# Moving-operand tiles at a pitch of 1152 bytes instead of 1056, in a one-layer decoder step

## Chip, cores and metric

One core of one Trainium2 chip. The metric is the device time of the program in microseconds. Before the change it is 1457.02 us, the median of three runs (1456.97 to 1458.39).

## What is computed

One layer of a hybrid decoder trunk for a prompt of 256 tokens and 8 sample tokens of one step each, 264 columns together, D_MODEL = 2048, all in fp32:

```python
ada = c @ w_ada + b_ada                       # six vectors per sequence: sh1, sc1, g1, sh2, sc2, g2
u   = x * (1 + sc1) + sh1
z_pool, x_conv, B, C, gate_p, gate_c = split(u @ w_in)          # 2048 x 8192
mix = (sigmoid(gate_p) * pool(z_pool) @ w_pool_up + sigmoid(gate_c) * (B * dwconv3(C * x_conv)) @ w_conv_up) @ w_o
x   = LN1(alpha * x + g1 * mix)
u2  = x * (1 + sc2) + sh2
x   = LN2(alpha * x + g2 * (square(relu(u2 @ w_ff1 + b_ff1)) @ w_ff2 + b_ff2))
```

The outputs are x for prompt and samples and the new states of the pooling and convolution branches. There are nine sequences (the prompt and eight samples), so every entry of ada is a column of nine values per feature.

## The kernel before

Activations are kept transposed: features on the 128 partitions, the 264 tokens in the free dimension, one tile of 128 features x 264 tokens (1056 bytes a partition) after the other. Each matrix product is done with high and low parts: `three` (lines 1590 to 1595) makes for every block of 128 x 128 weights three matmuls in the fp32r form, high weights by high activations (line 1593), high weights by low activations (line 1594), low weights by high activations (line 1595), all into one of four banks of the tensor `main`. The weights are the stationary operand and the activations the moving one, and every matmul comes with a weight load.

The moving operands lie in two buffers of 32 tiles each, which follow one another in SBUF. Uf (as fp32r: U, with M and Mf over its last eight tiles and on into the next buffer) holds u, u2, the pooled and mixed values; PB (as fp32r: H) holds projections, then the high and low parts of the squared ReLU. In U the low part of tile c of a group of four is four tiles behind the high one (KC = 4); in H it is 16 tiles behind. All starts follow from the pitch: tile t starts t * 1056 bytes into its buffer, and the buffers themselves start on a multiple of 128.

Weights come in units of 2048 elements a partition (1 MB). SyncE loads them into one of four slots of `raw`, in an order written out by hand, ACT writes the high part into w_hi (line 715), DVE the low part into w_lo (`lo_part`, line 1005), and TensorE uses them (`unit`, lines 1605 to 1619): 4 output tiles m by 4 chunks c by 3 = 48 matmuls. A slice of weights for (c, m) starts c * 2048 + m * 512 bytes into its slot. In most units m is the outer loop and c the inner one. In the first 14 units of the input projection, which have half the rows and twice the columns (`half_unit`), c takes two values: tiles 0 and 1 (low parts 4 and 5) in the first seven units, tiles 2 and 3 (low parts 6 and 7) in the others. In the first unit of every ff1 block (`first_chunks`) c is the outer loop, since u2 comes tile by tile: 12 matmuls in a row read tile c and tile 4 + c only.

Between the units TensorE computes ada. The stationary operand is a slice of 32 columns of c_t, of which nine are the sequences and the others zeros (c_t is 41 columns a chunk wide), and the moving one are rows of w_ada, for which idle parts of Uf, PB, G and `ada_raw` serve as landing room, taken as flat stretches of eight tiles. Results stand as rows in the PSUM tensors ps_ada, ps_adat and ps_a. DVE turns them with a transpose of 32 x 32 blocks into `ada_row` and adds the bias into `ada`: `turn_first` and `take_two` (lines 1102 to 1109) at the start, `take_group` (lines 1008 to 1018) three times for shift and scale of the first norm, `take_section` (lines 1020 to 1028) four times for GA1, SH2, SC2, GA2, each 16 tiles of 9 columns. The first `take_group` stands on DVE between the last split of half units and the split of unit 15.

At the end of the kernel small tables serve the last norm: POOL prepares `row_r` by way of `row_hi` (which lies over ada_row) and zeroes `stat_r` (over c_t) at lines 666 to 669, DVE and POOL write stat_r, and TensorE multiplies it with row_r (line 2029), 512 columns at a time; row_r begins on a multiple of 128 bytes. The means of the norms are plain fp32 matmuls of 264 columns (lines 1946 to 1956).

Of the kernel before, what the change touches and what calls it, by code (L numbers as in the profile page):

```python
# [23 lines left out]
F32 = mybir.dt.float32  # L24
F32R = mybir.dt.float32r
ALU = mybir.AluOpType
# [69 lines left out]
C_AT = SEQS  # L96
# [24 lines left out]
def build_layer(nc, a, o):  # L121
    with ExitStack() as ctx:
# [43 lines left out]
        mask = sb("mask", [P, 4])  # L166
        rcol = sb("rcol", [P, 2])
# [3 lines left out]
        hist = Uf[:, 24:32, :].rearrange("p t n -> p (t n)")  # L171
        x_rows = Uf[:, 8:24, :].rearrange("p t n -> p (t n)")[:, 0:2 * D].rearrange("p (k n) -> p k n", k=2)
# [8 lines left out]
        def quad_slot(spare, k):  # L181
            t = slice(spare, spare + 8) if k else slice(0, 8)
            return Uf[:, t, :].rearrange("p t n -> p (t n)")[:, 0:US]

        slots = ada_raw[:, :, :].rearrange("p s (c n) -> p s c n", c=KC)
        first_ada = [[eight_tiles(PB, 8 * u) for u in range(ADA_UNITS)],
                     [slots[:, 0], slots[:, 1], eight_tiles(G, 16), eight_tiles(G, 24)]]

        zs = PB[:, 28:32, :].rearrange("p t n -> p (t n)")
# [52 lines left out]
        section_ready = sem("section_ready")  # L242
# [57 lines left out]
        def eight_flat(w, t):  # L300
            return w[:, t:t + 8, :].rearrange("p t n -> p (t n)")[:, 0:US]

        gap_slot = [ada_raw[:, 0, :], ada_raw[:, 1, :], eight_flat(Uf, 0), eight_flat(Uf, 16),
                    eight_flat(PB, 8), eight_flat(PB, 16), eight_flat(PB, 24), eight_flat(PB, 0)]
# [260 lines left out]
        def _(pool):  # L565
            nc.gpsimd.memset(c_t[:, :, :], 0.0).then_inc(zeroed, 1)
# [72 lines left out]
            sc2, sh2, ga2 = ada[:, SC2:SC2 + NT, :], ada[:, SH2:SH2 + NT, :], ada[:, GA2:GA2 + NT, :]  # L639
# [27 lines left out]
            nc.gpsimd.memset(stat_r.bitcast(F32), 0.0)  # L667
            pool.drain().then_inc(stat_zero, 1)
            pool.wait_ge(stat_zero, 1)
# [6 lines left out]
            nc.gpsimd.memset(sum_x, 0.0).then_inc(sum_zeroed, 1)  # L676

# [32 lines left out]
        def _(act):  # L710
# [204 lines left out]
            def scale_u2(t):  # L915
                nc.scalar.activation(Uf[:, t + t // 4 * 4 + 4, 0:PROMPT], G[:, t, 0:PROMPT], ACT.Identity,
                                     bias=ada[:, SH2 + t, 0:1], scale=ada[:, SC2 + t, 0:1])
# [80 lines left out]
        def _(dve):  # L998
# [20 lines left out]

            def take_section(i):  # L1020

                dve.wait_ge(ada_used, section_used(i))
                nc.vector.transpose(ada_row[:, :], section_bank[i][:, :])
                dve.drain()
                tile = SECTIONS[i]
                bias = vec[:, tile + V_BADA:tile + V_BADA + NT].unsqueeze(2).to_broadcast([P, NT, SEQS])
                turned = ada_row[:, :].rearrange("p (t s) -> p t s", s=BLOCK)[:, :, 0:SEQS]
                tt(ada[:, tile:tile + NT, :], turned, bias, ALU.add).then_inc(section_ready, 1)
# [32 lines left out]
            cp(c_t[:, :, C_AT:C_AT + SEQS], ps_adat[:, 0:NT * SEQS].rearrange("p (t s) -> p t s", t=NT)).then_inc(c_t_ready, 1)  # L1061
# [57 lines left out]
            def take_second():  # L1119
                dve.wait_ge(first_rows, 2)  # L1120
                turn_first(ps_ada, 8, 4).then_inc(row_copied, 1)
                dve.drain()
                take_two(SH1 + 2, 8)
                take_two(SC1 + 2, 10).then_inc(ada_ready, 1)
# [6 lines left out]
            def take_first_scale():  # L1131
                dve.wait_ge(scale_rows, 1)
                turn_first(ps_scale, 4, 2)
                dve.drain()
                take_two(SC1, 4).then_inc(scale_ready, 1)
# [3 lines left out]
            def take_first_shift():  # L1139
                dve.wait_ge(first_rows, 1)  # L1140
                turn_first(ps_ada, 6, 2).then_inc(row_copied, 1)
                dve.drain()
                take_two(SH1, 6).then_inc(ada_ready, 1)
# [311 lines left out]
            for n in range(3):  # L1455
                for j in range(4):
                    lo_part((j + 1) % RAW, n * 4 + U_WO + j + 1)
                add_gated(n * 4 + U_WO + 3, n * 4, GA1)
# [7 lines left out]
            last_gated(15 + U_WO, GA1)  # L1466
# [3 lines left out]
            def sample_u2():  # L1470
# [5 lines left out]
                sc, sh = (ada[:, v:v + NT, 1:SEQS].rearrange("p (c e) n -> p c e n", e=KC) for v in (SC2, SH2))  # L1476
# [46 lines left out]
            def ff_quarter(q, first=False, last=False):  # L1523
# [18 lines left out]
                for i in range(4):  # L1542
                    for j in range(4):
                        if j == 2:
                            if last and i == 3:
                                last_gated(q * 32 + U_FF + 31, GA2)
# [559 lines left out]
```

## Time and profile before

| | before |
|---|---|
| median of three runs | 1457.02 us |
| the profiled execution | 1457.35 us |
| its span, first to last instruction | 1455.4 us |
| mean granted TensorE clock | 0.998 |
| TensorE busy | 99% of the span |
| chain that ended last | TensorE 96%, DVE 2%, DMA 1% |
| DMA, mean | 237 GB/s |

The profiled execution's time is 1.95 us more than its span; it stands 0.33 us above the median of the runs. In the profile PE is TensorE's matmul and PEld its weight load, DVE VectorE, ACT ScalarE, POOL GpSimd, SP SyncE. Matmuls are pipelined: the time of one from start to end is longer than the distance from one start to the next, and that distance is what they cost in a row. `L1593` is line 1593 of the kernel; `main<-U,w_hi` names output and inputs.

### The profile page before, as it was taken

What the parts mean: (1) busy time and instruction counts of PE and PEld (TensorE: products, weight loads), DVE (VectorE), ACT (ScalarE), POOL (GpSimd) and SP (SyncE); (2) the same over time, 40 slices, a digit from 0 to 9 for tenths busy, and PEclk for the clock granted to TensorE, in tenths of its full rate; (3) what the DMA queues carried; (4) which work ended last, traced back from release to release, by engine and by line L of the source; (5) the groups of instructions that cost most, each with busy time, mean ns of one, the idle gap of its engine ahead of it and who ended that gap; (6) DMA issues with size and microseconds to landing.
All of it is one profiled execution on the core that took longest, in us unless ns stands there. A gap on an engine that the chain in (4) does not pass through costs nothing.

```text
span 1455.4 us, 28268 instructions
## 1 busy us (share of the span) xinstructions
PE 1438.6 (99%) x12268; PEld 1370.0 (94%) x12268; DVE 853.0 (59%) x1036; ACT 528.3 (36%) x380; POOL 102.5 (7%) x102
## 2 busy tenths in 40 slices
PE   7999999999999999999999999999999999999998
PEld 6999999998889889897899999999999999999997
DVE  4777666565688656459754545454445544454557
ACT  2333322323335232225534333443334433343435
POOL 1000000000440000000060000000000000000800
PEclk9999999999999999999999999999999999999999
DMA  9988888887886786886765555655556545655541
GB/s 318 382 296 281 300 324 306 308 325 270 328 311 253 279 329 244 338 298 240 248 204 186 189 173 176 180 189 177 175 180 187 179 174 180 187 180 173 182 165 61
DMA packets 150529, 344.71 MB, mean 237 GB/s; under 512 B 6452, under 2 KB 17240, under 8 KB 142105
## 3 DMA queue, kind: packets, MB, share of 16 engines
q1 hardware_dynamic: 148642, 340.36, 68.1%
q0 software_dynamic: 896, 2.36, 0.5%
q8 instruction: 61, 1.00, 0.3%
q10 hardware_dynamic: 912, 0.85, 0.2%
q14 instruction: 18, 0.15, 0.0%
HBM read 341.24 MB, written 2.79 MB: 236 GB/s over the span
## 4 chain that ended last, share of the span: by engine, by line
PE 96%; DVE 2%; DMA 1%; ACT 0%; issue 0%; SPq 0%; DVEq 0%; ACTq 0%
PE main L1593 30%; PE main L1594 30%; PE main L1595 30%; PE ps_ada L1711 1%; PE ps_adat L1711 1%; PE ps_adat L1757 1%; PE ps_a L1711 1%; DMA PB<-in_w_ada 1%; PE ps_ada L1757 1%; DVE w_lo L1005 0%; PE ps_ada L1662 0%; SPq L439 0%; DVE G L1452 0%; PE ps_ada L1649 0%; ACT w_hi L715 0%
## 5 line engine op out<-in xcount | busy, mean ns | idle before, releaser
L715 ACT ACTIVATE w_hi<-raw 128x2048 fp32r<-128x2048 f32 (+1 forms) x227 | 429.7, 1894 | 884.5 <-PE main L1595 871.6
L1005 DVE TENSOR_TENSOR w_lo<-raw,w_hi 128x2048 fp32r<-128x2048 f32 (+1 forms) x212 | 483.3, 2280 | 451.2 <-ACT w_hi L715 450.6
L1593 PE MATMUL main<-U,w_hi 128*128 128x264 f32 x2318 | 660.9, 285 | 3.0 <-issue 1.3
L1595 PE MATMUL main<-U,w_lo 128*128 128x264 f32 x2318 | 658.1, 284 | 0.0
L1594 PE MATMUL main<-U,w_hi 128*128 128x264 f32 x2190 | 619.6, 283 | 0.0
L1593 PEld LDWEIGHTS main<-U,w_hi 128*128 128x128 f32 x2318 | 435.6, 188 | 25.8 <-issue 22.2
L1595 PEld LDWEIGHTS main<-U,w_lo 128*128 128x128 f32 x2318 | 435.0, 188 | 0.0
L1594 PEld LDWEIGHTS main<-U,w_hi 128*128 128x128 f32 x2190 | 411.6, 188 | 0.0
L1593 PE MATMUL main<-H,w_hi 128*128 128x264 f32 x1280 | 364.8, 285 | 0.0
L1595 PE MATMUL main<-H,w_lo 128*128 128x264 f32 x1280 | 362.2, 283 | 0.0
L1594 PE MATMUL main<-H,w_hi 128*128 128x264 f32 x1152 | 327.3, 284 | 0.0
L1593 PEld LDWEIGHTS main<-H,w_hi 128*128 128x128 f32 x1280 | 240.8, 188 | 3.5 <-issue 3.4
L1595 PEld LDWEIGHTS main<-H,w_lo 128*128 128x128 f32 x1280 | 240.4, 188 | 0.0
L1594 PEld LDWEIGHTS main<-H,w_hi 128*128 128x128 f32 x1152 | 216.7, 188 | 0.1
L1594 PE MATMUL main<-M,w_hi 128*128 128x264 f32 x256 | 72.8, 284 | 0.0
L1236 DVE TENSOR_TENSOR PB<-main,PB 128x264 f32<-128x264 f32 x96 | 38.3, 427 | 32.8 <-PE main L1595 32.7
L1236 DVE TENSOR_TENSOR G<-main,G 128x264 f32<-128x264 f32 x96 | 37.6, 427 | 27.2 <-PE main L1595 27.1
L1594 PEld LDWEIGHTS main<-M,w_hi 128*128 128x128 f32 x256 | 48.2, 188 | 0.1
L676 POOL MEMSET Uf<- 128x528 f32 x1 | 0.5, 543 | 594.4 <-PE main L1595 594.4
L1098 DVE TENSOR_TENSOR w_lo<-raw,w_hi 128x512 fp32r<-128x512 f32 x60 | 40.7, 682 | 0.5 <-ACT w_hi L715 0.5
L1352 DVE SCALAR_TENSOR_TENSOR X<-main,ada,X 128x256 f32<-128x256 f32 x72 | 34.1, 480 | 2.4 <-PE main L1595 1.4
L592 POOL TENSOR_TENSOR Uf<-Uf 128x2040 f32<-128x2040 f32 (+3 forms) x4 | 9.4, 2360 | 336.6 <-ACT Uf L817 336.2
(280 smaller groups left out, 636.7 us busy)
## 6 DMA issues: line engine op xcount, KB each, us to landing
raw<-in_w_ff SPq DMA_DIRECT2D x128, 1024.0 KB, 5.2
raw<-in_w_in SPq DMA_DIRECT2D x63, 1024.0 KB, 9.4
ada_raw<-in_w_ada SPq DMA_DIRECT2D x48, 1024.0 KB, 6.6
ada_raw<-in_w_ada SPq DMA_DIRECT2D x36, 512.0 KB, 6.4
raw<-in_w_o SPq DMA_DIRECT2D x16, 1024.0 KB, 9.7
Uf<-in_w_ada SPq DMA_DIRECT2D x10, 1024.0 KB, 10.6
Uf<-in_w_ada SPq DMA_DIRECT2D x16, 512.0 KB, 7.6
raw<-in_w_pool_up SPq DMA_DIRECT2D x8, 1024.0 KB, 9.3
```

The source lines that it names most:

```text
L592: g_tt(dst[:, first:PT, step:PROMPT], src[:, first:PT, step:PROMPT], src[:, first:PT, 0:PROMPT - step], ALU.add)
L676: nc.gpsimd.memset(sum_x, 0.0).then_inc(sum_zeroed, 1)
L715: nc.scalar.activation(w_hi[:, s % HL, 0:size], raw[:, s, 0:size], ACT.Copy).then_inc(hi_ready, 1)
L1005: tt(w_lo[:, s % HL, 0:size], raw[:, s, 0:size], w_hi[:, s % HL, 0:size].bitcast(F32), ALU.subtract).then_inc(unit_split, 1)
L1098: tt(lo, r, hi.bitcast(F32), ALU.subtract).then_inc(lo_pieces, 1)
L1236: tt(dst, bank[m][:, 0:TOK], dst, ALU.add).then_inc(psum_free, 1)
L1352: stt(xt, bank[m][:, 0:PROMPT], gt[:, 0:1], xt, ALU.mult, ALU.add)
L1593: mm(out, wh, x_hi, start=start, stop=False)
L1594: mm(out, wh, x_lo, start=False, stop=False)
L1595: return mm(out, wl, x_hi, start=False, stop=stop)
L1711: r = mm(section_bank[i][BLOCK * j:BLOCK * j + BLOCK, :], c_t[:, k, C_AT:C_AT + BLOCK], blocks[:, j], start=k == 0, stop=k == NT - 1)
L1757: r = mm(group_bank[t][BLOCK * j:BLOCK * j + BLOCK, 0:GROUP_COLS], c_t[:, 2 * n + c, C_AT:C_AT + BLOCK], blocks[:, c, j], start=n == 0 and ...
```

## The change

The tiles of both buffers get a pitch of TILE = 288 elements, 1152 bytes, of which 264 are used as before, so that every tile starts on a multiple of 128 bytes. The buffers become u_all and p_all; Uf, U, PB, H, M and Mf are views of the first 264 elements of each tile. Flat stretches for landing room are taken from the whole buffers.

The 64 tiles need 6144 bytes a partition more. They come from tables: ada keeps four sections instead of six (SH2 and SC2 are put where SH1 and SC1 were), c_t is packed to 9 columns a chunk (a stationary slice of 32 columns then holds the next chunks' columns behind its own nine), ada_row shrinks from 512 to 128 elements, so that a group is turned in two steps and a section in four, mask and rcol move into the unused end of the last tile of p_all, and stat_r and row_hi move into tiles 16 and 17 of u_all. Zeroing stat_r moves behind the last read of U by ff1.

The diff, cut to what bears on the above:

```diff
+TILE = 288
+ADA_GA1, ADA_SH2, ADA_SC2, ADA_GA2 = 2 * NT, 0, NT, 3 * NT
+SECTION_AT = (ADA_GA1, ADA_SH2, ADA_SC2, ADA_GA2)
...
-        Uf = sb("Uf", [P, 2 * NT, TOK])
-        U = overlay("U", [P, 2 * NT, TOK], F32R, at_u)
-        M = overlay("M", [P, NT, TOK], F32R, at_u + MIX_LO * TOK * 4)
-        Mf = overlay("Mf", [P, NT, TOK], F32, at_u + MIX_LO * TOK * 4)
+        u_all = sb("u_all", [P, 2 * NT, TILE])
+        at_m = at_u + MIX_LO * TILE * 4
         at_p = here()
-        assert at_p == at_u + 2 * NT * TOK * 4
-        PB = sb("PB", [P, 2 * NT, TOK])
-        H = overlay("H", [P, 2 * NT, TOK], F32R, at_p)
+        assert at_u % 128 == 0 and at_p == at_u + 2 * NT * TILE * 4
+        p_all = sb("p_all", [P, 2 * NT, TILE])
+        Uf, PB = u_all[:, :, 0:TOK], p_all[:, :, 0:TOK]
+        U = overlay("U", [P, 2 * NT, TILE], F32R, at_u)[:, :, 0:TOK]
+        H = overlay("H", [P, 2 * NT, TILE], F32R, at_p)[:, :, 0:TOK]
+        M, Mf = (overlay(name, [P, NT, TILE], dt, at_m)[:, :, 0:TOK] for name, dt in (("M", F32R), ("Mf", F32)))
...
-        ada = sb("ada", [P, 6 * NT, SEQS])
-        at_c = here()
-        c_t = sb("c_t", [P, NT, C_AT + 32])
-        at_row = here()
-        ada_row = sb("ada_row", [P, UC])
+        ada = sb("ada", [P, 4 * NT, SEQS])
+        c_t = sb("c_t", [P, (NT - 1) * SEQS + BLOCK])
+        ada_row = sb("ada_row", [P, KC * BLOCK])
...
-        mask = sb("mask", [P, 4])
-        rcol = sb("rcol", [P, 2])
+        spare = p_all[:, 2 * NT - 1, TOK:TILE]
+        mask, rcol = spare[:, 0:4], spare[:, 4:6]
...
-        row_hi = overlay("row_hi", [P, UC], F32R, at_row)[0:ROWS, :]
+        row_hi = overlay("row_hi", [P, UC], F32R, at_u + (NT + 1) * TILE * 4)[0:ROWS, :]
-        stat_r = overlay("stat_r", [P, PROMPT], F32R, at_c)[0:ROWS, :]
+        stat_r = overlay("stat_r", [P, PROMPT], F32R, at_u + NT * TILE * 4)[0:ROWS, :]
...
+        def c_chunk(k):
+            return c_t[:, SEQS * k:SEQS * k + BLOCK]
...
             pool.wait_ge(part_done, done(U_FF + 3 * 32 + 15))
             nc.gpsimd.memset(sum_x, 0.0).then_inc(sum_zeroed, 1)
+            nc.gpsimd.memset(stat_r.bitcast(F32), 0.0)
+            pool.drain().then_inc(stat_zero, 1)
...
+            def turn_four(bank, col, tile, to):
+                dve.drain()
+                nc.vector.transpose(ada_row[:, :], bank[:, col:col + KC * BLOCK])
+                dve.drain()
+                bias = vec[:, tile + V_BADA:tile + V_BADA + MT].unsqueeze(2).to_broadcast([P, MT, SEQS])
+                turned = ada_row[:, :].rearrange("p (t s) -> p t s", s=BLOCK)[:, :, 0:SEQS]
+                return tt(ada[:, to:to + MT, :], turned, bias, ALU.add)
+
             def take_group(t):
                 dve.wait_ge(ada_used, group_used(t))
-                nc.vector.transpose(ada_row[:, 0:GROUP_COLS], group_bank[t][:, 0:GROUP_COLS])
-                dve.drain()
-                turned = ada_row[:, 0:GROUP_COLS].rearrange("p (h t s) -> p h t s", h=2, s=BLOCK)
                 for h in range(2):
                     tile = h * NT + t * MT
-                    bias = vec[:, tile + V_BADA:tile + V_BADA + MT].unsqueeze(2).to_broadcast([P, MT, SEQS])
-                    r = tt(ada[:, tile:tile + MT, :], turned[:, h, :, 0:SEQS], bias, ALU.add)
+                    r = turn_four(group_bank[t], h * KC * BLOCK, tile, tile)
                 r.then_inc(ada_ready, 1)

             def take_section(i):
                 dve.wait_ge(ada_used, section_used(i))
-                nc.vector.transpose(ada_row[:, :], section_bank[i][:, :])
-                dve.drain()
...
+                for c in range(KC):
+                    r = turn_four(section_bank[i], c * KC * BLOCK, SECTIONS[i] + c * MT, SECTION_AT[i] + c * MT)
+                r.then_inc(section_ready, 1)
```

## Rows read from the trace of the kernel before

**Rows 1.** The page: the span, and busy time and instructions of each engine.

```profile
span 1455.4 us, 28268 instructions
...
PE 1438.6 (99%) x12268; PEld 1370.0 (94%) x12268; DVE 853.0 (59%) x1036; ACT 528.3 (36%) x380; POOL 102.5 (7%) x102
```

**Rows 2.** Windows, 712 to 1430 us: busy us and count per engine, PEclk, DMA share, GB/s.

```profile
712.00:1430.00 718.00, 718.00 (x5917) 717.93 (x5916) 374.08 (x353) 271.62 (x158) 54.50 (x48) 1.00 0.55 177
```

**Rows 3.** Groups by line and form, PE: count, busy us, mean ns, idle before.

```profile
L1593 PE MATMUL main<-U,w_hi 128*128 128x264 f32 x2318 | 660.9, 285 | 3.0 <-issue 1.3 <-DVE w_lo L1005 1.0 <-DVE w_lo L1300 0.5
L1595 PE MATMUL main<-U,w_lo 128*128 128x264 f32 x2318 | 658.1, 284 | 0.0
L1594 PE MATMUL main<-U,w_hi 128*128 128x264 f32 x2190 | 619.6, 283 | 0.0
L1593 PE MATMUL main<-H,w_hi 128*128 128x264 f32 x1280 | 364.8, 285 | 0.0
L1595 PE MATMUL main<-H,w_lo 128*128 128x264 f32 x1280 | 362.2, 283 | 0.0
L1594 PE MATMUL main<-H,w_hi 128*128 128x264 f32 x1152 | 327.3, 284 | 0.0
L1594 PE MATMUL main<-M,w_hi 128*128 128x264 f32 x256 | 72.8, 284 | 0.0
```

**Rows 4.** Timeline, PE: start us, length us; five starts, 12 matmuls apart, lines 1593 to 1595.

```profile
740.41 0.28 PE L1593 MATMUL main<-U,w_hi 128*128 128x264 f32 x1
...
741.87 0.28 PE L1593 MATMUL main<-U,w_hi 128*128 128x264 f32 x1
...
743.34 0.28 PE L1593 MATMUL main<-U,w_hi 128*128 128x264 f32 x1
...
744.80 0.28 PE L1593 MATMUL main<-U,w_hi 128*128 128x264 f32 x1
...
746.27 0.28 PE L1593 MATMUL main<-U,w_hi 128*128 128x264 f32 x1
```

**Rows 5.** Timeline, PE: two starts that lie three matmuls apart.

```profile
709.10 0.28 PE L1593 MATMUL main<-U,w_hi 128*128 128x264 f32 x1
...
709.45 0.28 PE L1593 MATMUL main<-U,w_hi 128*128 128x264 f32 x1
```

**Rows 6.** Timeline, PE: starts 72 matmuls apart, then starts 36 matmuls apart.

```profile
47.39 0.28 PE L1593 MATMUL main<-U,w_hi 128*128 128x264 f32 x1
...
56.11 0.28 PE L1593 MATMUL main<-U,w_hi 128*128 128x264 f32 x1
...
118.90 0.29 PE L1593 MATMUL main<-U,w_hi 128*128 128x264 f32 x1
...
123.30 0.29 PE L1593 MATMUL main<-U,w_hi 128*128 128x264 f32 x1
```

**Rows 7.** Timeline, PE: pairs near the end, with 264 and with 512 columns.

```profile
1440.36 0.61 PE L1946 MATMUL ps_adat<-Uf,hist_conv 128*128 128x264 f32 x2
...
1440.80 0.27 PE L2023 MATMUL ps_a<-cst,X 128*128 128x128 f32 x1
...
1449.02 0.39 PE L2029 MATMUL ps_b<-row_r,stat_r 35*128 35x512 f32 x1
...
1449.25 0.39 PE L2029 MATMUL ps_ada<-row_r,stat_r 35*128 35x512 f32 x1
```

**Rows 8.** Timeline, DVE, 125.5 to 127 us: the turn of one group, and what follows.

```profile
125.55 0.45 DVE L1011 STREAM_TRANSPOSE ada_row<-ps_adat 128x256 f32<-128x256 f32 x1
126.08 0.30 DVE L1017 TENSOR_TENSOR ada<-ada_row,vec 128x36 f32<-128x36 f32 x2
126.30 2.28 DVE L1005 TENSOR_TENSOR w_lo<-raw,w_hi 128x2048 fp32r<-128x2048 f32 x1
```

**Rows 9.** Timeline, PE: the start of the unit that waits for that DVE work.

```profile
129.12 0.31 PE L1593 MATMUL main<-U,w_hi 128*128 128x264 f32 x1
```

**Rows 10.** Line 1104, DVE: duration ns min/median/max, first and last start, forms.

```profile
L1104 DVE STREAM_TRANSPOSE ada_row<-ps_ada x2: 250/280/309, 21.3 to 64.0; 128x64 f32<-128x64 f32 x1, 128x128 f32<-128x128 f32 x1
```

More of the change, by code:

```diff
@@ L182, in quad_slot @@
             t = slice(spare, spare + 8) if k else slice(0, 8)
-            return Uf[:, t, :].rearrange("p t n -> p (t n)")[:, 0:US]
+            return u_all[:, t, :].rearrange("p t n -> p (t n)")[:, 0:US]
         slots = ada_raw[:, :, :].rearrange("p s (c n) -> p s c n", c=KC)
-        first_ada = [[eight_tiles(PB, 8 * u) for u in range(ADA_UNITS)],
+        first_ada = [[eight_tiles(p_all, 8 * u) for u in range(ADA_UNITS)],
                      [slots[:, 0], slots[:, 1], eight_tiles(G, 16), eight_tiles(G, 24)]]
-        zs = PB[:, 28:32, :].rearrange("p t n -> p (t n)")
+        zs = p_all[:, 28:32, :].rearrange("p t n -> p (t n)")
         Z_ROWS, ALL_ROWS = HIST + NS, HIST + NS + CH + NS
@@ L565, in _ @@
         def _(pool):
-            nc.gpsimd.memset(c_t[:, :, :], 0.0).then_inc(zeroed, 1)
+            nc.gpsimd.memset(c_t[:, :], 0.0).then_inc(zeroed, 1)
             pool.wait_ge(first_landed[ADA_UNITS - 1], 16)
@@ L637, in per_seq @@
                 return vec[:, col:col + NT].unsqueeze(2).to_broadcast([P, NT, SEQS])
-            sc2, sh2, ga2 = ada[:, SC2:SC2 + NT, :], ada[:, SH2:SH2 + NT, :], ada[:, GA2:GA2 + NT, :]
+            sc2, sh2, ga2 = (ada[:, v:v + NT, :] for v in (ADA_SC2, ADA_SH2, ADA_GA2))
             pool.wait_ge(section_ready, 3)
@@ L666, in _ @@
             nc.gpsimd.memset(ada_raw[:, 0, :], 0.0)
-            nc.gpsimd.memset(stat_r.bitcast(F32), 0.0)
-            pool.drain().then_inc(stat_zero, 1)
-            pool.wait_ge(stat_zero, 1)
+            pool.drain().then_inc(rows_zero, 1)
+            pool.wait_ge(rows_zero, 1)
             pool.dma_start(shift_rows, a["ln2_b"][0].partition_broadcast(P)).then_inc(shift_landed, 16)
@@ L1060, in _ @@
             dve.wait_ge(c_t_psum, 1)
-            cp(c_t[:, :, C_AT:C_AT + SEQS], ps_adat[:, 0:NT * SEQS].rearrange("p (t s) -> p t s", t=NT)).then_inc(c_t_ready, 1)
+            cp(c_t[:, 0:NT * SEQS], ps_adat[:, 0:NT * SEQS]).then_inc(c_t_ready, 1)
             unit_row = {i: cst[:, C_ID + i:C_ID + i + 1] for i in (0, 1, 2, 32, 33, 34)}
@@ L1120, in take_second @@
                 dve.wait_ge(first_rows, 2)
-                turn_first(ps_ada, 8, 4).then_inc(row_copied, 1)
+                turn_first(ps_ada, 0, 4).then_inc(row_copied, 1)
                 dve.drain()
-                take_two(SH1 + 2, 8)
-                take_two(SC1 + 2, 10).then_inc(ada_ready, 1)
+                take_two(SH1 + 2, 0)
+                take_two(SC1 + 2, 2).then_inc(ada_ready, 1)
                 dve.drain()
@@ L1132, in take_first_scale @@
                 dve.wait_ge(scale_rows, 1)
-                turn_first(ps_scale, 4, 2)
+                turn_first(ps_scale, 0, 2)
                 dve.drain()
-                take_two(SC1, 4).then_inc(scale_ready, 1)
+                take_two(SC1, 0).then_inc(scale_ready, 1)
                 dve.drain()
@@ L1475, in sample_u2 @@
                 g = G[:, 0:NT, PROMPT:TOK].rearrange("p (c e) n -> p c e n", e=KC)
-                sc, sh = (ada[:, v:v + NT, 1:SEQS].rearrange("p (c e) n -> p c e n", e=KC) for v in (SC2, SH2))
+                sc, sh = (ada[:, v:v + NT, 1:SEQS].rearrange("p (c e) n -> p c e n", e=KC) for v in (ADA_SC2, ADA_SH2))
                 tt(s, g, sc, ALU.mult)
@@ L1648, in first_half_unit @@
                     for q in range(KC):
-                        r = mm(out[BLOCK * q:BLOCK * q + BLOCK, 0:2 * BLOCK], c_t[:, KC * u + j, C_AT:C_AT + BLOCK],
+                        r = mm(out[BLOCK * q:BLOCK * q + BLOCK, 0:2 * BLOCK], c_chunk(KC * u + j),
                                blocks[:, q], start=u == 0 and j == 0, stop=u == ADA_UNITS - 1 and j == KC - 1)
@@ L1661, in second_unit @@
                     for q in range(KC):
-                        r = mm(ps_ada[BLOCK * q:BLOCK * q + BLOCK, 0:4 * BLOCK], c_t[:, KC * u + j, C_AT:C_AT + BLOCK],
+                        r = mm(ps_ada[BLOCK * q:BLOCK * q + BLOCK, 0:4 * BLOCK], c_chunk(KC * u + j),
                                blocks[:, q], start=u == 0 and j == 0, stop=u == ADA_UNITS - 1 and j == KC - 1)
@@ L1710, in section_unit @@
                 for j in range(KC):
-                    r = mm(section_bank[i][BLOCK * j:BLOCK * j + BLOCK, :], c_t[:, k, C_AT:C_AT + BLOCK], blocks[:, j],
+                    r = mm(section_bank[i][BLOCK * j:BLOCK * j + BLOCK, :], c_chunk(k), blocks[:, j],
                            start=k == 0, stop=k == NT - 1)
@@ L1757, in group_unit @@
                         r = mm(group_bank[t][BLOCK * j:BLOCK * j + BLOCK, 0:GROUP_COLS],
-                               c_t[:, 2 * n + c, C_AT:C_AT + BLOCK], blocks[:, c, j],
+                               c_chunk(2 * n + c), blocks[:, c, j],
                                start=n == 0 and c == 0, stop=n == NT // 2 - 1 and c == 1)
```

29 lines of the change are left out of this document (12 added, 17 removed).

## The prediction, made before the changed kernel ran

> **What bounds the kernel now.** I read the page first. TensorE is busy for 1438.6 of 1455.4 us, and no other engine for more than 59% of the span [rows 1]; the weight loads, 94% busy, run beside the matmuls. So time can go or come in two ways only: in how close the matmuls follow each other, and in gaps of TensorE, of which there are 16.8 us in all. Next the windows. In the 718 us from 712 to 1430 us there are 5917 matmuls, TensorE has no gap, and the granted clock is 1.00, which is the 2.4 GHz level [rows 2]. 718 / 5917 gives 121.3 ns from one start to the next, nearly all of it for the form 128x264. That spacing is the quantity to forecast, since the DMA share there is only 0.55 and DVE is busy for 374 us [rows 2]. Then the groups by form, for the count: 2318 + 2318 + 2190 + 1280 + 1280 + 1152 + 256 = 10,794 matmuls that read U, H or M, the tensors whose pitch changes [rows 3]. **One nanosecond of spacing is therefore worth 10.8 us.** Their mean duration of 283 to 285 ns is no spacing: durations overlap, and I count starts only.
>
> **Is there anything to win in the spacing?** Two matmuls near the end that read plain fp32, also with 264 columns, take 1440.80 - 1440.36 = 0.44 us together, 220 ns each [rows 7]. That is the half-rate form; half of it, 110 ns, is what the columns alone would cost at full rate. The large matmuls take 121.3 ns, so some 11 ns of each, 10,794 x 11.3 = 122 us in all, are something else. The change bets that this is the start address.
>
> **Does the start address matter now?** At 1056 bytes a tile starts at 0, 32, 64 or 96 bytes past a multiple of 128, by its number modulo 4. This kernel holds a test of that. In the first chunks of a feed-forward block (first_chunks) the loop over c is outermost, so 12 matmuls in a row read tiles c and 4 + c only, and all start at the same remainder. The five starts are 740.41, 741.87, 743.34, 744.80 and 746.27: the 12 with remainder 0 take 1.46 us, those with 32, 64 and 96 take 1.47, 1.46 and 1.47 us [rows 4]. **The tiles that already lie on a multiple of 128 bytes take 121.7 ns each, the mean of all 48 is 5.86 / 48 = 122.1 ns.** With starts to 0.01 us a quarter is known to 0.8 ns per matmul; a gain of several ns from aligned starts would stand out, and there is none.
>
> Two rows say that the address is not quite without effect. In the half-width units of the input projection, 72 matmuls with remainders 0 and 32 take 56.11 - 47.39 = 8.72 us, 121.1 ns each; 36 with 64 and 96 take 123.30 - 118.90 = 4.40 us, 122.2 ns each [rows 6]. And where c runs inside, the three with remainder 64 take 709.45 - 709.10 = 0.35 us, 117 ns each [rows 5], though they are not on a multiple of 128 either. So the spacing moves by a few ns with what came before, and its mean stays between 121 and 122.5 ns in every stretch.
>
> **The change part by part.**
> (1) The pitch. The count of matmuls and their columns stay. By the aligned quarter the spacing would be 0.4 ns below its own block and 0.4 ns above the 718 us window: -4 to +4 us; both are within what the rows resolve, and I take 0.
> (2) Operands of several tiles (the four-tile splits of DVE and ACT, POOL's windows) get a gap of 96 bytes between tiles. They keep their elements, and in the large stretch DVE is busy for 374 of 718 us [rows 2]. 0.
> (3) The turn of a group on DVE. Now one transpose of 256 columns and two additions, from 125.55 to 126.08 + 0.30, that is 0.83 us [rows 8]. After: twice a transpose of 128 columns (309 ns [rows 10]), an addition of 36 columns (about 0.19 us, since two overlap into 0.30 [rows 8]) and two drains of about 0.08 us (126.08 - 125.55 - 0.45 [rows 8]): 2 x 0.66 = 1.3 us, 0.5 us more, three times. Behind the first of them DVE has the 2.28 us split of unit 15 to do, which ends at 126.30 + 2.28 = 128.58 [rows 8]; TensorE starts that unit at 129.12 [rows 9]. The cover is 0.54 us, and an eviction that frees the banks is behind the split as well: I count 0.5 us on the path, between 0 and 1. The other two lie in the full-width input units, where a unit lasts 48 matmuls, 5.9 us [rows 4], of which the split and the evictions leave DVE idle for some: 0; without that cover they would cost 0.5 us each.
> (4) The turn of a section, four times: one transpose of 512 columns and one addition become four transposes, additions and pairs of drains, 4 x 0.66 = 2.6 us, about 1.5 us more each. DVE is behind TensorE's need by none of them in the trace before; if all lost their cover it would be 6 us. 0.
> (5) The copy of c_t, the memset of c_t, and stationary slices that now hold the next chunk's columns as well: same count, same width. The memset of stat_r moves behind the last read of U, in POOL's queue, long before its reader at the end; row_hi moves to U's room and waits for the same event. 0. The drains before the additions are inside (3) and (4). No DMA is added or moved in size.
>
> Sum: 1457.35 us (the profiled execution; its span is 1455.4) + 0 + 0.5 = 1457.9 us, and 0.3 us less against the median of the runs, 1457.02: **1457.5 us**.
>
> **The rivals.**
> *A, the forecast: the spacing keeps its mean.* For it: the four equal quarters [rows 4]. Its own range is 0.8 ns either way, which is how exactly the quarters are known and how far the stretches of [rows 6] differ from 121.3, so 9 us either way: 1449 to 1467 us. Chance 0.45.
>
> *B, aligned starts do save time once all operands have them.* In the quarter with remainder 0 the tiles for high and low parts lie 128 bytes apart modulo 256; after the change they start alike, a pattern that the trace never shows in a long stretch. Two rows price it. The pair with 512 columns, whose operand starts on a multiple of 128, has 1449.25 - 1449.02 = 0.23 us, 0.449 ns a column [rows 7], which is 118.6 ns for 264 columns: 10,794 x 2.7 = 29 us less. The fastest three in the trace take 117 ns [rows 5]: 46 us less. That gives 1411 to 1428 us, and I put B at 1420 us. Its far end is 110 ns, 1335 us [rows 7]. Against it: [rows 4], and that the 117 ns belong to remainder 64. Chance 0.30.
>
> The Trainium skill, page TensorE: Matmul & The Clock Gate, section Back-to-back issue gap, gives columns / 2.4 + 2.5 ns for a warm matmul, 112.5 ns here. This trace does not agree, with 121.3 ns, for a form that the page did not time. If the padding brought the spacing to the page's value, the kernel would come to 1457 - 95 = 1362 us, as an estimate from that page; it is not in the sum.
>
> *C, slower: moving operand and weights meet.* Every weight slice starts on a multiple of 512 bytes, and a weight load runs beside every matmul: 717.93 us of 718 [rows 2]. After the change each moving tile starts at the same remainder modulo 128 as the weights that load beside it; before, three tiles in four were shifted against them. If equal remainders make the two streams meet, every matmul pays. The price is that of the slow stretches: 122.2 ns [rows 6] to 122.5 ns (1.47 / 12, [rows 4]), 0.9 to 1.2 ns more, 10 to 13 us: 1469 us with part 3. It decides from a mean spacing of 121.6 ns up. For it: the fastest three have remainder 64, not 0 [rows 5]; against it: the quarter with remainder 0 is no slower than its neighbours. Chance 0.25.
>
> That the change does not do what it says can hardly be: it asserts that the first tile starts on a multiple of 128.
>
> **How the numbers follow.** About 0.2%, 3 us, is what can be told from no change; that is 0.27 ns of spacing, much less than the stretches differ by, so A itself splits: 0.22 within it, 0.10 faster, 0.13 slower. With B faster and C slower: faster 0.40, same 0.22, slower 0.38. The time is A's. The range has to reach B and C: from 1408 us, below B's 117 ns, to 1472 us, above C; one in ten is left out at either end.
>
> **What would show it.** In the profile after: 5917 or so matmuls between 712 and 1430 us for A, 6050 to 6140 for B, about 5870 for C. The four quarters of first_chunks would be alike within 0.02 us in any case, since all tiles then start alike; if they are alike and short, B is right. The turns of sections show six more operations each and no new wait of TensorE; at 129 us there is one of up to 0.6 us. A mean spacing under 120 ns makes the forecast wrong, and so does one over 122.2.

## The result, and the profile after

The changed kernel takes 1462.24 us (median of ten runs, 1461.11 to 1463.22), the kernel before in the same session 1458.86 us (1456.97 to 1459.78): ratio 1.0025, 95% interval 1.0015 to 1.0035. **It is 0.25% slower, 3.4 us**, and the prediction's range holds it. The profiled execution took 1463.22 us. Most of the ten times of the kernel before lie near one end or the other of their range, and its profiled execution (1457.35 us) lies near the lower end, so the two profiled times differ by 5.9 us, more than the medians.

The page after, its span and engines, answers to [rows 1]:

```profile
span 1461.2 us, 28333 instructions
...
PE 1442.6 (99%) x12268; PEld 1373.7 (94%) x12268; DVE 860.3 (59%) x1063; ACT 528.6 (36%) x380; POOL 106.0 (7%) x102
```

TensorE's gaps are 18.6 us (16.8 before); 4.0 of the 5.8 us more of span are busy time, of matmuls that are the same in number and shape. The window of [rows 2] after (busy us and count per engine, then clock, DMA share, GB/s):

```profile
712.00:1430.00 718.00, 718.00 (x5901) 717.75 (x5900) 369.97 (x356) 269.20 (x156) 57.03 (x48) 1.00 0.56 179
```

718 / 5901 = 121.7 ns against 121.3. Over the distances under 150 ns between neighbouring large matmuls, some 10,680 pairs in either trace, the mean is 121.66 ns after and 121.36 before: 0.30 x 10,794 = 3.2 us. How it comes about is seen in the timeline of TensorE after, in the block of [rows 4]. The first five starts are 12 matmuls apart, the loop over c outermost; then come two of the part where c is innermost:

```profile
744.39 0.29 PE L1601 MATMUL main<-U,w_hi 128*128 128x264 f32 x1
...
745.85 0.28 PE L1601 MATMUL main<-U,w_hi 128*128 128x264 f32 x1
...
747.32 0.29 PE L1601 MATMUL main<-U,w_hi 128*128 128x264 f32 x1
...
748.78 0.28 PE L1601 MATMUL main<-U,w_hi 128*128 128x264 f32 x1
...
750.22 0.29 PE L1601 MATMUL main<-U,w_hi 128*128 128x264 f32 x1
750.59 0.29 PE L1601 MATMUL main<-U,w_hi 128*128 128x264 f32 x1
...
752.05 0.29 PE L1601 MATMUL main<-U,w_hi 128*128 128x264 f32 x1
```

The quarters take 1.46, 1.47, 1.46 and 1.44 us, though their starts are now all alike modulo 128. From 750.59 us on, 12 matmuls take 1.46 us, 1460 ns in the trace's own nanoseconds, and the steady units repeat the same twelve distances to about 1 ns, between 116 and 127 ns, whatever buffer they read. Before, most units that read U stood at 121.1 ns, and the four output parts (12 matmuls each) of those that read H between 120.2 and 122.1 ns. So a steady unit repeats a pattern, another one after the change than before, and for units of U its mean moved by half a nanosecond.

The turn of the first group, DVE after, answers to [rows 8], and TensorE's wait behind it to [rows 9]:

```profile
126.33 0.32 DVE L1017 STREAM_TRANSPOSE ada_row<-ps_adat 128x128 f32<-128x128 f32 x1 [0.21 <-issue]
126.73 0.20 DVE L1021 TENSOR_TENSOR ada<-ada_row,vec 128x36 f32<-128x36 f32 x1
127.00 0.32 DVE L1017 STREAM_TRANSPOSE ada_row<-ps_adat 128x128 f32<-128x128 f32 x1
127.59 0.20 DVE L1021 TENSOR_TENSOR ada<-ada_row,vec 128x36 f32<-128x36 f32 x1 [0.27 <-issue]
127.70 2.29 DVE L1011 TENSOR_TENSOR w_lo<-raw,w_hi 128x2048 fp32r<-128x2048 f32 x1
```

```profile
129.73 0.28 PE L1603 MATMUL main<-U,w_lo 128*128 128x264 f32 x1
130.47 0.36 PE L1601 MATMUL main<-U,w_hi 128*128 128x264 f32 x1 [0.46 <-DVE G L1263]
```

The turn lasts 127.79 - 126.33 = 1.46 us. TensorE then waits 0.46 us for the eviction behind the split, and its lag against the trace before grows by 0.7 us there. The rest of the lag, matmul by matmul: 0.8 us at 69 us (the start-up's transfers), 1.5 at 157, 2.5 at 436, 3.55 at 536, 4.4 at 928 and 5.7 us at 1414 us. Of the step between 436 and 536 us 0.8 us is a single wait at 473 us. ACT's splits for the pooling product waited for their weights, DVE's split behind them came late, and TensorE with it:

```profile
470.22 1.92 ACT L721 ACTIVATE w_hi<-raw 128x2048 fp32r<-128x2048 f32 x1 [0.66 <-DMA raw<-in_w_pool_up]
472.82 1.92 ACT L721 ACTIVATE w_hi<-raw 128x2048 fp32r<-128x2048 f32 x1 [0.69 <-DMA raw<-in_w_pool_up]
...
473.12 0.36 PE L1601 MATMUL main<-U,w_hi 128*128 128x264 f32 x1 [1.24 <-DVE w_lo L1308]
```

ACT has these waits for the pooling weights in none of the nine other traces of the layer, before, changed or varied, so they belong to this execution and not to the change. The start-up's share differs from trace to trace as well: at 69 us the control below stands 0.5 us behind the trace before, the kernel with the old pitch and the new tables 0.05 us ahead of it. Of the 5.8 us between the two spans 3.2 are thus spacing, 0.7 the turn, and 1.6 these two.

### The profile page after: what moved, and what is told of

The parts are those of the page before. It is cut to its first block, busy times and chain, and to the rows that moved or that the text cites. A ratio compares the mean times of both kernels' runs of the same rounds, so it can differ in the third digit from the quotient of the medians.

```text
span 1461.2 us, 28333 instructions
## 1 busy us (share of the span) xinstructions
PE 1442.6 (99%) x12268; PEld 1373.7 (94%) x12268; DVE 860.3 (59%) x1063; ACT 528.6 (36%) x380; POOL 106.0 (7%) x102
## 4 chain that ended last, share of the span: by engine, by line
PE 95%; DVE 2%; DMA 1%; issue 0%; DVEq 0%; ACT 0%; SPq 0%; ACTq 0%
PE main L1601 30%; PE main L1602 29%; PE main L1603 29%; PE ps_ada L1719 1%; PE ps_adat L1719 1%; PE ps_adat L1765 1%; PE ps_a L1719 1%; DMA p_all<-in_w_ada 1%; DMA raw<-in_w_pool_up 1%; DVE w_lo L1011 1%; PE ps_ada L1765 1%; PE ps_ada L1670 0%; DVE G L1460 0%; PE ps_ada L1657 0%; SPq L444 0%
## 5 line engine op out<-in xcount | busy, mean ns | idle before, releaser
L1244 DVE TENSOR_TENSOR p_all<-main,p_all 128x264 f32<-128x264 f32 x96 | 38.2, 428 | 32.3 <-PE main L1603 32.0
L597 POOL TENSOR_TENSOR u_all<-u_all 128x2040 f32<-128x2040 f32 (+3 forms) x4 | 10.7, 2678 | 338.0 <-ACT u_all L823 337.6
```

The lines of the kernel that those rows point to most:

```text
L597: g_tt(dst[:, first:PT, step:PROMPT], src[:, first:PT, step:PROMPT], src[:, first:PT, 0:PROMPT - step], ALU.add)
L1244: tt(dst, bank[m][:, 0:TOK], dst, ALU.add).then_inc(psum_free, 1)
```

## The experiments

First theory: the spacing is set by where the moving operand starts relative to the weights used beside it, and the pitch of 1152 bytes fixes this at a slightly bad place. First rival: the turns and the packed tables cost the 3.4 us. Each kernel of the layer was timed 4 to 11 times in the same session as the kernel before, and the ratios are against that; "spacing" is that mean over its one trace. The three kernels of bare matmul series were executed once each; places that stand in two of them agree to 0.02 ns.

**Old pitch, new tables.** The changed kernel with

```diff
-TILE = 288
+TILE = 264
-        spare = p_all[:, 2 * NT - 1, TOK:TILE]
-        mask, rcol = spare[:, 0:4], spare[:, 4:6]
+        mask, rcol = sb("mask", [P, 4]), sb("rcol", [P, 2])
```

> The changed kernel with the pitch back at 1056 bytes, the tables as changed (mask and rcol have room of their own again). Theory 1, the pitch costs by the spacing of the matmuls: the mean spacing between 712 and 1430 us goes back from 121.67 to 121.3 ns, the kernel loses 10,794 x 0.3 = 3.2 us against the changed one, and is 0 to 1 us slower than the kernel before, by the turn of the first group alone. Theory 2, the tables cost (turns in four steps, order of POOL's work): it stays 3 to 4 us slower than the kernel before, and the spacing between waits is that of before anyway.

**New turns alone.** The kernel before with `take_group` and `take_section` by `turn_four`, tables and pitch untouched.

> The kernel before with groups and sections turned 128 columns at a time, as in the change, and nothing else. Theory 1 (the pitch costs, the turns little): 0.5 us slower than before, between 0 and 1, with TensorE waiting about 0.6 us at 129 us into the span and nowhere else. Theory 2 (the turns cost): 2 us or more, with new waits behind the turns of the sections.

Old pitch, new tables: 1459.0 us, ratio 1.0009 (1.0000 to 1.0018). New turns: 1458.6 us, ratio 1.0007 (0.9998 to 1.0016). Windows of the two:

```profile
712.00:1430.00 718.00, 718.00 (x5914) 717.73 (x5913) 373.23 (x358) 270.68 (x158) 56.80 (x48) 1.00 0.56 178
```

```profile
712.00:1430.00 718.00, 718.00 (x5917) 717.93 (x5916) 372.94 (x358) 270.90 (x158) 55.62 (x48) 1.00 0.56 178
```

The spacing is back at 121.38 and 121.37 ns. The turns and tables are worth some 1 us, which the intervals hardly tell from nothing, and the pitch the larger part: 2.3 us by the two ratios (1.0025 and 1.0009, whose intervals just touch), 3.0 us by the spacing.

**All tiles at 64 modulo 128.** The changed kernel with `vec` (1088 bytes) allocated ahead of at_u and the assertion set to 64. **A pitch of 1088 bytes.** The changed kernel with TILE = 272.

> The changed kernel with vec allocated ahead of the two buffers, so that every tile starts 64 bytes past a multiple of 128 at the pitch of 1152. Theory 1a, what counts is how the moving operand's start lies against that of the weights that load beside it (multiples of 512): the spacing changes from 121.67 ns, and by the quarter of first_chunks with remainder 64 (three matmuls in 360 ns at its best) it may fall to 120.0 ns, 18 us less. Theory 1b, the pitch alone counts, or nothing but the number of bytes: the spacing stays at 121.67 ns and the time within 1 us of the changed kernel.

> The changed kernel with a pitch of 1088 bytes, 17 x 64: tiles start 0 and 64 bytes past a multiple of 128 in turn. Theory 1a (starts against weights): a spacing of its own, between 120 and 122.5 ns, so -15 to +12 us. Theory 1b (a start that is a multiple of 64 is as good as one of 128, only the bytes count): 121.67 ns as in the changed kernel, within 1 us of it.

Operand at 64: 1457.42 us, ratio 0.9996 (0.9987 to 1.0005), spacing 121.20 ns. Pitch 1088: 1466.59 us, ratio 1.0059 (1.0045 to 1.0073), spacing 122.18 ns. Windows in this order:

```profile
712.00:1430.00 718.00, 718.00 (x5920) 717.73 (x5919) 373.32 (x359) 271.79 (x158) 56.82 (x48) 1.00 0.56 178
```

```profile
712.00:1430.00 718.00, 718.00 (x5859) 717.97 (x5857) 366.89 (x353) 266.80 (x154) 55.49 (x48) 1.00 0.56 178
```

No tile of the first lies on a multiple of 128, and it is faster than the changed kernel, where all do. That an aligned start is good in itself has fallen.

**Series of matmuls.** 36 series of 96 full-rate matmuls (4 parts x 4 chunks x 3, twice), with chosen starts, columns and types, no other engine at work; one execution. The whole layer is left out.

> A kernel that computes nothing of the layer: it copies inputs to outputs and runs 36 series of 96 matmuls each on TensorE, with no other engine at work, each series three matmuls per slice of weights as in the layer (high by high, high by low, low by high), with its own starts of the moving operand, its own place of the weights, or its own number of columns. Theory 1a (starts against weights): series that differ only in the start's remainder (0, 32, 64, 96, 128, 192 bytes) have different spacings, by 1 to 3 ns, and shifting weights and moving operand both by 64 bytes gives the spacing of both unshifted. Theory 1b (only bytes count): all of them have the same spacing, near 121 ns. Either way the series with the pitches 1056 and 1152 should show 121.1 and 121.67 ns, as the traces of the layer do. If the excess over 110 ns comes from weight loads beside the matmuls, it is one amount per matmul and the same for 512 columns as for 256; if it comes from the moving stream itself, it grows with the columns. The bf16 series shows whether the excess belongs to fp32r, the plain fp32 series should show 220 to 222 ns.

Mean of the last 48 distances, ns:

```
pitch      1056 121.12   1152 121.67   1088 122.79   1120 121.10   1216 122.23   1280 120.00
1152, operand at 64:     121.10
all starts of one remainder (0, 32, 64, 96, 128, 192):  121.40 122.23 120.94 121.67 123.33 120.00
columns    128 111.67    192 111.67    256 120.00    272 125.33    320 146.67    384 173.33    512 226.67
bf16       264 112.50    512 215.83    plain fp32 264 222.50 (two records a matmul: 445)
```

The trace shows such numbers as distances of starts. Pitch 1152, then the remainder 128; 48 matmuls lie between the two lines of each, 5.84 us (121.7 ns) and 5.92 us (123.3 ns):

```profile
65.68 0.28 PE L110 MATMUL main<-x,w_lo 128*128 128x264 f32 x1
...
71.52 0.28 PE L110 MATMUL main<-x,w_lo 128*128 128x264 f32 x1
...
185.83 0.29 PE L190 MATMUL main<-x,w_lo 128*128 128x264 f32 x1
...
191.75 0.28 PE L190 MATMUL main<-x,w_lo 128*128 128x264 f32 x1
```

With no DVE, ACT or DMA beside it, TensorE alone gives the layer's values: 121.1 at 1056, 121.67 at 1152, 121.1 with the operand at 64, 122.8 at 1088 (the layer's mean is 122.2, but most of its full units stand at 122.8). So the effect needs no other engine; it comes with the places that TensorE reads. In bf16 the cost above 110 ns (264 columns at 2.4 GHz) is 2.5 ns; in fp32r it is 9 to 13 ns. The expectation named a test of where this cost comes from. The answer is that it does not grow with the columns: above columns / 2.4 it is 13.3 ns at 256, 320, 384 and 512 columns alike (11.4 and 12.0 at 264 and 272), one amount per matmul, which is what was expected if it comes from the weight loads beside them. A weight load lasts 188 ns in fp32r and 98 ns in bf16. That the loads are the cause is not shown by this.

**Places against places.** 30 series: weights moved by 32 to 384 bytes, both halves or one, and the operand; one execution, the layer left out.

> 30 series of 96 full-rate matmuls each, with the weights of both halves (and of one alone) moved up by 32 to 384 bytes against the moving operand at pitches of 1056 and 1152 bytes, and the operand moved against the weights; the layer itself is left out. Theory that the spacing goes by the place of the operand relative to the weights beside it: each pitch runs through the same few values as the weights move (120.0 to 123 ns), a move of weights and operand by the same amount gives back the value of no move (1152: 121.7 ns for operand and weights both +64), and one shift brings the pitch of 1152 to 120.0 to 120.5 ns. Rival, that only the operand's own place counts: the series with the weights moved all stay at 121.1 ns (pitch 1056) and 121.7 ns (1152). Second rival, that the absolute places of both count: moving both alike changes the value too, as the earlier series with a constant start did (121.4 ns at 0 and 0, 120.0 ns at 64 and 64).

```
pitch 1152, weights moved (0, 32, 64, 96, 128): 121.67 121.10 121.12 122.23 121.67
pitch 1152, operand moved (32, 64, 96):         122.23 121.10 121.10
pitch 1152, operand and weights both by 64:     121.67
pitch 1152, only high or only low weights by 64: 120.00 120.00
pitch 1152, weights moved (192, 256):            121.12 121.67
pitch 1056, weights moved (0, 32, 64, 96, 128, 192): 121.10 121.10 122.08 121.67 120.54 122.79
pitch 1056, weights moved (256, 384):            121.12 120.54
pitch 1056, only high or only low weights by 64: 122.10 121.67
```

At 1152, moving the operand by 32 does what moving the weights by 96 does, and moving both does nothing: the distance counts. While both weight buffers move together it counts modulo 128 at 1152 (64 is like 192) and modulo 256 at 1056 (128 is like 384, but not like 0). And there are three places, not two: high weights, low weights, operand. Only the low weights moved by 64, pitch 1152, 48 matmuls in 5.76 us, 120.0 ns:

```profile
230.59 0.28 PE L213 MATMUL main<-x,w_lo 128*128 128x264 f32 x1
...
236.35 0.28 PE L213 MATMUL main<-x,w_lo 128*128 128x264 f32 x1
```

**Back in the layer: the weight buffers 64 bytes apart.** The changed kernel with

```diff
         w_hi = sb("w_hi", [P, HL, US], F32R)
+        vec = sb("vec", [P, V_ALL])
         at_w = here()
         w_lo = sb("w_lo", [P, HL, US], F32R)
...
-        assert at_u % 128 == 0 and at_p == at_u + 2 * NT * TILE * 4
+        assert at_u % 128 == 64 and at_p == at_u + 2 * NT * TILE * 4
...
-        vec = sb("vec", [P, V_ALL])
```

> The changed kernel with the table of vectors (1088 bytes) allocated between the rounded weights and their remainders, so that these two buffers differ by 64 modulo 128; the remainders and the moving operand keep their distance to each other. Theory (spacing goes by the distance, modulo 128 bytes at this pitch, between the operand and each of the two weight buffers): as in the series with one of the weight buffers moved by 64 bytes, 120.0 ns for every steady unit, so some 5983 large matmuls between 712 and 1430 us, and 1.67 ns x 10,794 = 18 us less than the changed kernel: 1443 to 1446 us. Rival, that the series do not carry over to the layer's gaps and waits, where other work takes the time up: 1452 to 1462 us at a spacing that falls by less than 0.8 ns. Rival, that only the operand's own place counts: 1457.5 us, as with the operand at 64 modulo 128.

**Control: everything moved by 64.** The same, `vec` one line higher, ahead of w_hi.

> The changed kernel with the table of vectors allocated ahead of both weight buffers: weights and operand all move by 64 modulo 128, their distances stay. Theory of distances: 121.67 ns as in the changed kernel, some 5901 matmuls between 712 and 1430 us, 1461 to 1463 us. Rival, that the operand's own place counts: 121.3 ns and 1457.5 us, as when it alone stood at 64 modulo 128.

Weight buffers 64 apart: **1441.45 us, ratio 0.9880 (0.9865 to 0.9895)**, 1.2% faster than the kernel before, 1.4% faster than the change as made. Control: 1461.92 us, ratio 1.0029 (1.0018 to 1.0040). Windows in this order:

```profile
712.00:1430.00 718.00, 717.68 (x6000) 715.63 (x5999) 384.65 (x387) 282.07 (x185) 57.88 (x51) 1.00 0.56 177
```

```profile
712.00:1430.00 718.00, 718.00 (x5903) 717.76 (x5901) 370.88 (x357) 269.74 (x156) 56.98 (x48) 1.00 0.56 179
```

The control has the spacing of the changed kernel, 121.66 ns, and its time, so a joint move by 64 bytes changes nothing here. In the faster one 24 matmuls take 2.85 us, 118.9 ns each, in the timeline of TensorE:

```profile
1000.05 0.28 PE L1601 MATMUL main<-H,w_hi 128*128 128x264 f32 x1
...
1002.90 0.28 PE L1601 MATMUL main<-H,w_hi 128*128 128x264 f32 x1
```

Its mean over the layer is 119.52 ns: (121.66 - 119.52) x 10,794 = 23.1 us less than the control, of which 20.5 arrive. In the two traces TensorE is busy for 21.0 us less, its gaps are 1.7 us longer (18.7 against 17.0 us), and 1.5 us are lost behind the last large matmul, where the granted clock is 0.90 from 1419 to 1436 us, against 1.00 from 1438 to 1455 us in the control. The expectation of 1443 to 1446 us and 120.0 ns was missed, to the better side: it was taken from the series with one weight buffer moved up by 64, while the layer's edit moves the other weight buffer and the operand. Modulo 128 these are the same places, modulo 256 they are not, and the map below has both, at 120.00 and 118.90 ns.

The same kernel also shows that the places do not fix the spacing alone. Behind a wait of 0.90 us at 554.6 us its matmuls fall into a pattern of 122.2 ns and keep it for 100 us, in the last of the up projection and three of the four blocks of the output projection; in the last block, behind a matmul for a mean that stands between them at 655.3 us, the old 118.9 ns come back. Instructions and places are those of one loop, here 48 matmuls of the second block and 48 of the last, 5.87 and 5.71 us:

```profile
618.21 0.28 PE L1601 MATMUL main<-H,w_hi 128*128 128x264 f32 x1
...
624.08 0.28 PE L1601 MATMUL main<-H,w_hi 128*128 128x264 f32 x1
...
660.05 0.28 PE L1601 MATMUL main<-H,w_hi 128*128 128x264 f32 x1
...
665.76 0.28 PE L1601 MATMUL main<-H,w_hi 128*128 128x264 f32 x1
```

The granted clock is 1.00 in both, and DMA does not decide it: from 503 to 520 us, with a DMA share of 0.87, the spacing is 118.9 ns, from 618 to 655 us, with 0.80, it is 122.2. So one set of places can hold two patterns, and which one runs depends on how it was entered; what decides that was not tried.

**The old pitch, 128 bytes farther.** The kernel before with `sb("pad", [P, 32])` ahead of at_u. **The old pitch with the weight buffers apart.** The kernel before with `vec` between w_hi and w_lo.

> The kernel before with 128 bytes left free ahead of the moving operand's buffers, pitch 1056 as it was. Theory of distances: the series at this pitch fell from 121.1 to 120.54 ns with the weights 128 bytes away; if all units follow it, 0.6 x 10,794 = 6 us less, but the units of the second buffer and of odd parts were not tried at this distance and may stand 1 ns higher: 1448 to 1457 us, spacing 120.5 to 121.3 ns. Rival, that pitch 1056 passes all remainders anyway and the distance averages out: 1457 to 1458 us, 5917 matmuls between 712 and 1430 us.

> The kernel before at its pitch of 1056 bytes, with the table of vectors allocated between the two weight buffers, as in the version that took 1441.5 us at 1152. Theory (what counts is the pattern of distances that a pitch runs through, and 1152 with the buffers 64 apart is one of the few that stay at 120 ns): the series at 1056 with one of the weight buffers moved by 64 stood at 121.7 and 122.1 ns, so 0.3 to 0.9 ns above the kernel before: 1460 to 1468 us, some 5880 to 5905 matmuls between 712 and 1430 us. Rival, that the 64 bytes between the weight buffers bring the gain whatever the pitch: 1441 to 1445 us and 120 ns. Rival, that the place of the table of vectors, not that of the buffers, made the difference: also below 1450 us.

128 bytes farther: 1453.72 us, ratio 0.9972 (0.9962 to 0.9983), spacing 121.21 ns. That is 1.7 us by spacing; 1.6 us more is gained in the first 69 us of the one trace, which was not followed up. Weight buffers apart: 1470.43 us, ratio 1.0090 (1.0075 to 1.0104), spacing 122.56 ns. Windows in this order:

```profile
712.00:1430.00 718.00, 718.00 (x5924) 717.93 (x5923) 375.80 (x355) 273.79 (x164) 54.58 (x48) 1.00 0.56 177
```

```profile
712.00:1430.00 718.00, 718.00 (x5862) 718.00 (x5860) 364.71 (x344) 268.44 (x159) 54.86 (x48) 1.00 0.56 179
```

**With `vec` between the weight buffers the time is 20.5 us under the control at the pitch of 1152, and 13.3 us above the kernel before at 1056.** Neither the 64 bytes nor the table's new place help by themselves. The spacing came out 0.5 ns worse than the 122.1 ns of the nearest series; that series moved one weight buffer by 64 and not the other two places, which modulo 256 is another position, and the layer's own position at 1056 was not among the series.

**The map at 1152.** 37 series, one execution, the layer left out.

> 37 series of 96 full-rate matmuls at pitch 1152: 32 places in a grid (operand at 0, 32, 64, 96 bytes against the rounded weights, the remainders at 0 to 224 in steps of 32) and five checks on the version at 1441.5 us, which is operand and remainders both at 64; the layer itself is left out. Theory of distances: the operand and remainders at 64 stand at 120.0 ns or at the layer's 118.9, the three moved up together by 64 or 128 give the same value, the tile distance of 16 instead of 4 between the operand's two parts changes nothing, and the grid spans 119 to 123 ns. Rival, that the layer's 118.9 ns comes from something besides the three places (its accumulators, its other engines' traffic): no series is under 120.0 ns, operand and remainders at 64 among them. Second rival, absolute places: the three moved together change by more than 0.3 ns.

Rows: operand against the high weights; columns: low weights against the high weights, bytes; ns:

```
operand     0      32      64      96     128     160     192     224
   0     121.67  121.10  120.00  121.77  122.21  123.33  121.67  121.12
  32     122.21  121.67  122.12  122.50  121.67  122.21  121.10  122.21
  64     121.10  121.10  118.90  121.12  121.10  121.10  120.00  121.10
  96     121.10  122.79  120.00  121.67  121.10  122.21  121.58  122.69
```

The change as made is the upper left cell. The faster version is the cell 64, 64: 118.90 ns, the layer's most frequent value, and the lowest of the 32. Moved up together by 64 and by 128 it stays at 118.90, and so with 16 tiles between high and low operand instead of four. The columns 0 and 128, 64 and 192 differ, so between the two weight buffers the distance counts modulo 256 at least; with the high weights alone moved up by 64, which is operand and low weights at 192, it is 120.00. Its timeline, and that of the worst cell (operand 0, low weights 160), 48 matmuls in 5.70 and 5.92 us:

```profile
255.49 0.28 PE L229 MATMUL main<-x,w_lo 128*128 128x264 f32 x1
...
261.19 0.28 PE L229 MATMUL main<-x,w_lo 128*128 128x264 f32 x1
...
99.18 0.29 PE L125 MATMUL main<-x,w_lo 128*128 128x264 f32 x1
...
105.10 0.28 PE L125 MATMUL main<-x,w_lo 128*128 128x264 f32 x1
```

The rival that the layer's 118.9 needed its accumulators or the traffic of other engines has fallen.

## Why the prediction was right in its range and wrong in its number

- **What bounds the kernel.** Right, and all else rests on it: most of the 3.4 us, and what the best version gains, is spacing.
- **The range and the number.** The range of 64 us reaches over all three rivals, so that it holds the result says little. The forecast of 0.5 us more became 3.4 us more, just past the 3 us that the prediction set for slower, an outcome that it gave 0.38.
- **Step (1), the pitch, taken as 0.** This is the term that was mis-sized: +0.30 ns, 3.2 us, inside its bounds of -4 to +4. The time came out 4.7 us above the forecast. Of that 1.8 us is the starting point: the ten runs of the kernel before have a median of 1458.86 us, the three that the forecast started from 1457.02. The other 2.9 us are the difference between 3.4 and 0.5; by the trace the two costs come to 3.9 us, 3.2 for the spacing and 0.7 for the turn.
- **Its reading of [rows 4].** The step asked whether an aligned tile is fast, with the weights left out of the question. The control and the series show that it is the distances to the two weight buffers that count. A quarter of 12 matmuls also says little about a steady spacing: after the change, four quarters of equal remainders modulo 128 take 1.46, 1.47, 1.46 and 1.44 us, so "alike within 0.02 us" failed too.
- **Its reading of [rows 7].** The two records 220 ns apart are not two matmuls but one: line 1946 issues a single plain fp32 matmul, and in the series 96 such matmuls leave 192 records, 222.5 ns apart. A plain fp32 matmul of 264 columns costs 445 ns, and that half of 220 ns is the price of the columns does not follow from the row. The 110 ns itself is close to what bf16 takes, 112.5 ns.
- **Rival A** described the outcome best by its own band of 0.8 ns, but its mechanism, that the address hardly matters, is wrong. It matters by 4.4 ns between the cells of the map, an estimated 48 us of this kernel; the 121.36 and 121.66 ns of the two pitches lie in the middle of that span.
- **Rival B**, aligned starts save time: did not happen, and the operand at 64 beat it. Yet a spacing near the 118.6 ns that B took from [rows 7] was within reach, 118.9 ns, at other places than the ones it named.
- **Rival C**, operand and weights meet at equal remainders: its deciding point was 121.6 ns, and 121.66 is just past it, while the 5901 matmuls of the window lie between the 5917 of A and the 5870 of C; moving the operand alone gave 0.46 ns back, moving both gave nothing. It had the sign and named the right pair. Two things in it are wrong: its price, 3.2 us and not 10 to 13, since the 122.2 to 122.5 ns of [rows 4, 6] belong to other distances; and that equal remainders are the bad case. In the map they are middling, and in the best cell operand and low weights are equal.
- **Step (3), the turn of a group.** Predicted 1.3 us on DVE and 0.5 us on the path with the eviction behind the split; measured 1.46 us, a wait of 0.46 us for that eviction, 0.7 us of lag. **Step (4)**: as predicted, no new wait behind the turn of a section.
- **Steps (2) and (5), nothing.** DVE is busy for 7.3 us more in all, nearly all of it hidden. With only the turns the time rose by 1.0 us (interval -0.3 to 2.3), with the tables as well by 1.3 us (0 to 2.6); that is what can be said of everything but the pitch. In the trace with only the turns 0.7 us of lag is the first group's; another 0.3 us arises between 300 and 460 us, where TensorE waits 0.21 us behind DVE, whose addition of 2112 columns took 4.45 us instead of 3.14, beside work of POOL that now ends 2.1 us later.
- **The rule of the Trainium skill** (TensorE: Matmul & The Clock Gate, Back-to-back issue gap) gives, for the gap of an isolated warm matmul, 112.5 ns for 264 columns and 215.8 for 512. The series in bf16 agree to 0.1 ns (112.50, 215.83). Those in fp32r do not, with 118.9 to 123.3 and 226.67: the prediction did well not to take 1362 us from it.

## What to carry to other kernels

Where TensorE is back to back in fp32r, the three places that it reads in turn (each weight buffer and the operand) are a tuning knob, here worth 2% between the best and the worst layer (1441.5 and 1470.4 us), and a padding or a table moved is a blind turn of it. Run bare matmul series over a grid of distances before changing a pitch, with all three places where the layer will have them, modulo 256 and not 128. Then measure the layer, since the table between the weight buffers gave the best layer at 1152 and the worst at 1056, and since a wait can throw a unit into a slower pattern. A layout that is even somewhere says nothing: ask what is read beside it.

## What the runs showed of the hardware that was not expected

- In the series, full-rate fp32r matmuls of 264 columns and weights of 128 follow each other at 118.9 to 123.3 ns, by their places; at 128 and at 192 columns the spacing is 111.67 ns, from 256 to 512 columns it grows from 120.00 to 226.67, 0.42 ns a column.
- One set of places can hold two patterns, 118.9 and 122.2 ns, each for tens of microseconds, in the layer with the weight buffers 64 bytes apart. How many other stretches this explains was not followed up.
- Most values come in steps (118.90, 120.00, 121.10, 121.67, 122.2, 122.8, 123.3), with cycles of few matmuls that repeat to about a nanosecond. What makes the steps was not found.
- One more observation stands against pure distances: with all starts of one remainder, a joint move of weights and operand by 64 bytes changed 121.40 into 120.00 ns. At the pitches of the layer no such case was seen: at 1152 a joint move by 64 left 121.67 ns, and at 1056 the operand moved by 32 and the weights by 64 gave the 121.10 ns of the weights moved by 32 alone.
